# First blocks loaded whole, window queries interleaved in pairs, and norm gains spread by TensorE, in an encoder layer on eight cores

### What does this kernel compute?

```python
u = rmsnorm(h, attn_norm_g)
qa, ka, va, qb, kb, vb = split(u @ w_in)
oa = global_axial_attention(qa, ka, va, q_norm_g, k_norm_g, tabs)   # 8 heads, 2 key/value heads, RoPE
ob = window_sink_attention(qb, kb, vb, rel_bias_table, sink)        # |i-j| <= 128, bias by bucket, sink logit
h = h + concatenate([oa, ob]) @ w_out
h = h + square(relu(rmsnorm(h, mlp_norm_g) @ w_up)) @ w_down        # 2048 -> 8192 -> 2048
e = rmsnorm(p @ ple_w, ple_norm_g)
h = h + sigmoid(rmsnorm(h, gate_norm_g) @ w_gate) * e
return rmsnorm(h, final_norm_g)
```

### What does the change do?

The first block of x and the first weight unit are loaded with one DMA each (before: four column parts each, interleaved). The bias lies in rows of (query, head parity) and comes with four DMAs instead of two, behind the last key/value unit instead of behind unit 9; `h`, `p`, `valid` and the sinks come later too, the rotary tables and the gains of q and k some units later. The sinks come straight in the layout that is used. The queries are transposed with the identity by `transpose` instead of multiplied with `turn`, and the copies out of PSUM, two for each half instead of one, put the window queries in reversed order with the two heads interleaved. The mean square of the core's own tokens is taken from that of all tokens (two small products) instead of from `h`, so one pass of ScalarE over `h` falls away. Four idle matmuls are added behind the first two transposes. `ple_norm_g` and `final_norm_g` come as two rows of 4 KB each, which a product with a row of ones spreads over 64 partitions each, in PSUM; ScalarE copies them back.

```diff
-            for k in range(CB):
-                part = slice(k * P, (k + 1) * P)
-                sp.dma_start(raw[:, 0, :].rearrange("p (t c) -> p t c", t=TT)[:, :, part], x_v[:, :, part]).then_inc(first_x_in[k], 16)
-                sp.dma_start(raw_of(0)[:, cols(k)], weights[0, :, cols(k)]).then_inc(first_w_in[k], 16)
-                if k == 1:
-                    load_bias_parts()
+            sp.dma_start(raw[:, 0, :].rearrange("p (t c) -> p t c", t=TT), x_v[:, :, cols(0)]).then_inc(first_x_in[0], 16)
+            sp.dma_start(raw_of(0), weights[0]).then_inc(first_w_in[0], 16)
             load_x(1)
+            load_bias_parts()
...
-                for s in range(2):
-                    skewed = bass.AP(tensor=bias_scratch.tensor, offset=s * PITCH + REL0 - OWN0 - (TOK - 1),
-                                     ap=[[1, TOK], [2 * PITCH, HEADS // 2], [1, BAND]])
-                    sp.dma_start(bias[rows(s), :, :], skewed).then_inc(bias_in, 16)
+                for n in range(HEADS // 2):
+                    skewed = bass.AP(tensor=bias_scratch.tensor, offset=2 * n * PITCH + REL0 - OWN0 - (TOK - 1),
+                                     ap=[[1, TOK], [PITCH, 2], [1, BAND]])
+                    sp.dma_start(bias[:, n, :], skewed).then_inc(bias_in, 16)
...
-                if u == 9:
-                    load_bias()
-                if u == 11:
+                if u == 16:
                     sp.dma_start(cos[:, :, :], c_cos.rearrange("(t p) c -> p t c", p=P)).then_inc(consts_in["rope"], 16)
+                if u == 17:
                     sp.dma_start(sin[:, :, :], c_sin.rearrange("(t p) c -> p t c", p=P)).then_inc(consts_in["rope"], 16)
-                if u == 12:
+                if u == 18:
...
-                if u == 13:
+                if u == U_OUT - 1:
+                    load_bias()
+                    logits = bass.AP(tensor=sink_logits.tensor, offset=0, ap=[[0, TOK], [1, 2], [1, HEADS - 1]])
+                    sp.dma_start(sink[:, :], logits).then_inc(consts_in["sinks"], 16)
+                    sp.dma_start(valid[:, :], c_valid.to_broadcast([P, BAND])).then_inc(consts_in["valid"], 16)
+                if u == U_OUT + 6:
                     load_folded(h, x[OWN0:OWN0 + TOK, :], "h")
...
-                if u == 18:
+                if u == U_OUT + 7:
                     sp.dma_start(p_tok[:, :], p).then_inc(consts_in["p"], 16)
...
                 if u == late:
-                    load_folded(gate, ple_norm_g.to_broadcast([TOK, D]), "ple_g")
-                    load_folded(final_gain, final_norm_g.unsqueeze(0).to_broadcast([TOK, D]), "final_g")
+                    for s in range(2):
+                        first, cut = slice(s * TOK, s * TOK + 1), slice(s * FOLD, (s + 1) * FOLD)
+                        sp.dma_start(gate[first, :], ple_norm_g[:, cut]).then_inc(consts_in["ple_g"], 16)
+                        sp.dma_start(final_gain[first, :], final_norm_g.unsqueeze(0)[:, cut]).then_inc(consts_in["final_g"], 16)
...
+            def keep_warm(n):
+                for i in range(n):
+                    pe.matmul(bank[rows(i % 2), 0, :], zeros[:, 0:TOK], zeros[:, :].unsqueeze(1).to_broadcast([P, CB, P]), start=True, stop=True)
...
             transpose_x(0)
             transpose_x(1)
+            keep_warm(WARM_UP // 2)
...
-                    norm_sum(N_X, 1)
...
                         unit(q_unit(n), B_Q, xt[:, n, OWN0:OWN0 + TOK], n == 0, n == KT - 1)
+                        if n == KT - 3:
+                            pe.wait_ge(x_mean, 1)
+                            for s in range(2):
+                                last = pe.matmul(bank[rows(s), B_NORM, 0:1], ident[:, 0:TOK], x_ms[:, OWN0 // P:OWN0 // P + 1],
+                                                 start=True, stop=True)
+                            last.then_inc(norm_mm, 1)
...
-                        last = pe.matmul(bank[:, B_Q[half], n * P:(n + 1) * P], q_tok[:, head * HD:(head + 1) * HD], turn[:, 0:2, :],
-                                         start=True, stop=True)
+                        last = pe.transpose(bank[:, B_Q[half], n * P:(n + 1) * P], q_tok[:, head * HD:(head + 1) * HD], ident[:, :])
...
+            def widen(gain_rows, name, turns):
+                pe.wait_ge(ones_ready, 1)
+                pe.wait_ge(consts_in[name], 32)
+                if turns:
+                    pe.wait_ge(gain_wide, 2 * turns)
+                for s in range(2):
+                    for b in range(2):
+                        first = slice(s * TOK, s * TOK + 1)
+                        last = pe.matmul(bank[rows(s), B_DOWN[b], :], ones[first, :], gain_rows[first, cols(b)], start=True, stop=True)
+                last.then_inc(gain_mm, 1)
...
+                    if c == 0 and k == FB // 2 + 1:
+                        widen(gate, "ple_g", 0)
+                    if c == 0 and k == FB // 2 + 4:
+                        widen(final_gain, "final_g", 1)
...
-                if k == KT - 3:
-                    act.wait_ge(consts_in["h"], 32)
-                    act.activation(junk[:, :], h[:, :], ACT.Square, accum_out=sumsq[:, N_X, 0:1]).then_inc(h_squared, 1)
...
-            act.activation(qt_half(0), q_bank(0), ACT.Copy).then_inc(qt_act, 1)
+            for window in range(2):
+                act.activation(qt_part(0, window), q_part(0, window), ACT.Copy).then_inc(qt_act, 1)
...
+            for turn_, wide in enumerate((gate, final_gain)):
+                act.wait_ge(gain_mm, turn_ + 1)
+                for b in range(2):
+                    act.activation(wide[:, cols(b)], bank[:, B_DOWN[b], :], ACT.Copy).then_inc(gain_wide, 1)
```

More of the change, by code:

```diff
@@ L164, in build @@
         final_gain = sb("final_gain", [P, FOLD], f32)
-        qt = sb("qt", [P, 2, HEADS, TOK], f32, at=at)
+        qt = sb("qt", [P, 2, HEADS * TOK], f32, at=at)
         kat = sb("kat", [P, KVH, SEQ], f32, at=at)
@@ L190, in build @@
         fold_sum = sb("fold_sum", [P, P], f32)
-        turn = sb("turn", [P, 4, TOK], f32)
+        turn = sb("turn", [P, 2, TOK], f32)
         norm_g = sb("norm_g", [P, 3, KT], f32)
         table = sb("table", [BUCKETS, HEADS], f32)
-        sinks = sb("sinks", [P, HEADS], f32)
-        sink = sb("sink", [P, HEADS // 2], f32)
+        sink = sb("sink", [P, HEADS - 1], f32)
         p_tok = sb("p_tok", [TOK, D_PLE], f32)
@@ L200, in build @@
         zeros = sb("zeros", [P, P], f32)
+        ones = sb("ones", [P, TOK], f32)
         junk = sb("junk", [P, FOLD], bf16)
@@ L226, in build @@
         slot_in = [sem(f"slot_in{s}") for s in range(SLOTS)]
-        first_x_in, first_w_in = ([sem(f"first_{a}_in{b}") for b in range(CB)] for a in "xw")
+        first_x_in, first_w_in = ([sem(f"first_{a}_in")] for a in "xw")
         last_in = [sem(f"last_in{b}") for b in range(CB)]
@@ L230, in build @@
                                                  "h", "final_g", "ple_g")}
+        ones_ready, gain_mm, gain_wide = sem("ones_ready"), sem("gain_mm"), sem("gain_wide")
         zeros_ready, fold_ready, power_ready, turn_ready = sem("zeros_ready"), sem("fold_ready"), sem("power_ready"), sem("turn_ready")
@@ L236, in build @@
                                                             sem("bias_ready"))
-        sink_ready, tables_ready = sem("sink_ready"), sem("tables_ready")
+        tables_ready = sem("tables_ready")
         h_squared, norm_mm, norm_mean, norm_ready = sem("h_squared"), sem("norm_mm"), sem("norm_mean"), sem("norm_ready")
@@ L281, in tr_bank, with q_part, qt_part @@
             return bank[:, B_TR[half], :].rearrange("p (j s n) -> p j s n", j=FB // 2, s=2)
+        def q_part(half, window):
+            return bank[:, B_Q[half], :].rearrange("p (j s n) -> p j s n", j=HEADS // 2, s=2)[:, :, window, ::-1 if window else 1]
+        def qt_part(half, window):
+            t = qt[:, window, half * COLS // 2:(half + 1) * COLS // 2]
+            return t.rearrange("p (i n s) -> p i s n", i=2, s=2) if window else t.rearrange("p (j n) -> p j n", n=TOK)
         @block.sync
@@ L330, in _ @@
                     store_bias()
-                if u == 9:
-                    load_bias()
-                if u == 11:
+                if u == 16:
                     sp.dma_start(cos[:, :, :], c_cos.rearrange("(t p) c -> p t c", p=P)).then_inc(consts_in["rope"], 16)
+                if u == 17:
                     sp.dma_start(sin[:, :, :], c_sin.rearrange("(t p) c -> p t c", p=P)).then_inc(consts_in["rope"], 16)
-                if u == 12:
+                if u == 18:
                     sp.dma_start(qk_gain[:, 0, :], q_norm_g.to_broadcast([P, HD])).then_inc(consts_in["qk_g"], 16)
                     sp.dma_start(qk_gain[:, 1, :], k_norm_g.to_broadcast([P, HD])).then_inc(consts_in["qk_g"], 16)
-                if u == 13:
+                if u == U_OUT - 1:
[4 more added lines that the diff above has]
+                if u == U_OUT + 6:
                     load_folded(h, x[OWN0:OWN0 + TOK, :], "h")
-                if u == 16:
```

(67 more changed lines are left out.)

### What does the profiler show before the change?

One profiled execution on the slowest core, in us unless ns is written; L12 is line 12 of the kernel. 1 busy time (PEld: TensorE's weight loads), 2 busy tenths in 40 slices (PEclk: granted clock), 3 DMA queues, 4 the chain that ended last, 5 costly groups with the idle time before them and its releaser, 6 DMA issues.

```text
span 641.3 us, 4911 instructions; the slowest of 8 cores (629.7 to 641.3 us)
## 1 busy us (share of the span) xinstructions
PE 487.0 (76%) x2018; PEld 197.2 (31%) x2018; DVE 96.4 (15%) x176; ACT 86.9 (14%) x208; POOL 17.4 (3%) x23
## 2 busy tenths in 40 slices
PE   8999979799999999866667666666666667666763
PEld 4464555588343333211112111112111112112111
DVE  4242256663401000000000000000000000001002
ACT  3241335472310002000000000001000001001002
POOL 0000222100000000000000000000000000000001
PEclk9998898889888889899999999999999999999897
DMA  7999999974899999999999999999999999999981
GB/s 171 344 331 288 268 358 343 340 272 190 250 331 323 342 339 349 346 348 332 338 346 345 344 346 326 345 342 347 346 336 333 344 347 349 346 323 343 343 300 39
DMA packets 35126, 203.55 MB, mean 317 GB/s; under 512 B 4144, under 2 KB 8304, under 8 KB 11552
## 3 DMA queue, kind: packets, MB, share of 16 engines
q1 hardware_dynamic: 34944, 202.98, 93.8%
q10 hardware_dynamic: 160, 0.26, 0.1%
HBM read 202.68 MB, written 0.54 MB: 317 GB/s over the span
## 4 chain that ended last, share of the span: by engine, by line
DMA 58%; PE 21%; DVE 1%; ACT 1%; issue 0%; POOL 0%; SPq 0%; POOLq 0%; DVEq 0%; ACTq 0%
DMA raw<-in_weights 37%; PE bank L421 13%; DMA raw_late<-in_weights 11%; DMA raw_last<-in_weights 10%; PE bank L443 1%; PE bank L446 1%; PE bank L449 1%; PE bank L542 1%; PE bank L523 1%; PE bank L531 1%; PE bank L500 0%; SPq L289 0%; PE bank L533 0%; ACT junk L692 0%; POOL q_rstd L406 0%
## 5 line engine op out<-in xcount | busy, mean ns | idle before, releaser
L421 PE MATMUL bank<-raw,act_b 128*64 128x512 f32 x416 | 105.0, 632 | 36.6 <-DMA raw<-in_weights 35.7
L421 PE MATMUL bank<-raw,act_a 128*64 128x512 f32 x368 | 91.0, 623 | 36.9 <-DMA raw<-in_weights 36.6
L421 PE MATMUL bank<-raw_late,act_a 128*64 128x512 f32 x200 | 50.6, 630 | 24.7 <-DMA raw_late<-in_weights 24.4
L421 PEld LDWEIGHTS bank<-raw,act_b 128*64 128x64 f32 x416 | 28.0, 141 | 104.5 <-issue 62.2
L421 PE MATMUL bank<-raw_late,act_b 128*64 128x512 f32 x176 | 43.1, 615 | 16.8 <-DMA raw_late<-in_weights 16.8
L421 PEld LDWEIGHTS bank<-raw,act_a 128*64 128x64 f32 x368 | 24.2, 140 | 102.0 <-DMA raw<-in_weights 63.6
L1020 DVE TENSOR_SCALAR y<-bank,rstd 128x512 f32<-128x512 f32 x4 | 3.0, 750 | 289.3 <-PE bank L421 289.3
L792 ACT ACTIVATE y<-bank,rstd 128x512 f32<-128x512 f32 x4 | 2.8, 688 | 313.8 <-PE bank L421 313.8
L443 PE MATMUL bank<-w_hi,x_hi 128*128 128x512 f32 x112 | 35.8, 438 | 5.5 <-ACT w_hi L658 5.5
L421 PE MATMUL bank<-raw,xt 128*64 128x512 f32 x128 | 34.4, 688 | 3.8 <-DMA raw<-in_weights 3.8
L446 PE MATMUL bank<-w_lo,x_hi 128*128 128x512 f32 x112 | 32.7, 410 | 0.8 <-DVE w_lo L834 0.8
(11 more groups left out here) (137 smaller groups left out, 258.5 us busy)
## 6 DMA issues: line engine op xcount, KB each, us to landing
raw<-in_weights SPq DMA_DIRECT2D x122, 1024.0 KB, 32.8
raw_late<-in_weights SPq DMA_DIRECT2D x48, 1024.0 KB, 33.3
raw_last<-in_weights SPq DMA_DIRECT2D x14, 1024.0 KB, 33.2
raw<-in_x SPq DMA_DIRECT2D x3, 1024.0 KB, 15.2
raw<-in_weights SPq DMA_DIRECT2D x8, 256.0 KB, 14.9
raw<-in_x SPq DMA_DIRECT2D x4, 256.0 KB, 5.6
bias<-bias_scratch SPq DMA_DIRECT2D x2, 384.0 KB, 9.2
h<-in_x SPq DMA_DIRECT2D x2, 256.0 KB, 13.4
```

The costliest lines, as they stand in the source:

```text
L421: last = pe.matmul(bank[rows(b // 2), banks[b % 2], :], act, raw_of(u)[:, cols(b)], start=start, stop=stop)
```

### How long did it take before?

| | before |
| --- | --- |
| median of 3 runs | 642.89 us (642.67 to 646.98) |
| profiled execution | 643.08 us, span 641.3 us |
| TensorE busy | 487.0 us (76%) |
| VectorE busy | 96.4 us (15%) |
| ScalarE busy | 86.9 us (14%) |
| GpSimd busy | 17.4 us (3%) |
| moved by DMA | 203.55 MB, mean 317 GB/s |
| chain that ended last | DMA 58%, TensorE 21% |
| cores | 629.7 to 641.3 us, granted clock 0.931 to 0.970 |

### What was predicted before the run?

Limits in turn: weights just in time for TensorE, TensorE's pace to the end of the second key/value pass, then the weight stream at 342 GB/s. Sum: 642.9 - 3.1 - 4.0 - 1.5 = 634.3 us, range 629 to 641 us.

### What happened to the run time?

The kernel now needs 0.98% less time.

| | before | changed |
| --- | --- | --- |
| median | 642.89 us (641.01 to 646.98, 21 runs) | 636.67 us (634.86 to 647.5, 21 runs) |
| ratio, 95% interval | | 0.9902 (0.9884 to 0.992) |
| profiled execution | 643.08 us, span 641.3 us | 641.63 us, span 639.8 us |
| moved by DMA | 203.55 MB, 35126 packets | 202.52 MB, 32830 packets |

A forecast was written before the change was run, and what follows sets the result against it.

The forecast's parts named there:

- two of three terms: From 642.9 us the sum took off 3.1 (gain bytes), 4.0 (fewer early TensorE waits) and 1.5 us (query transposes).
- The bytes of the gains: Behind the attention, where the DMA engines are full: 1.05 MB less at 342 GB/s, 3.1 us less.
- The start: Up to the keys and values: 6.5 of 8.1 us of TensorE's waits gone, less late start and clock, 4.0 us net.
- The late first product: At the kernel's beginning: the first product may wait for its whole block, about 2 us more.
- the whole first blocks: In the first loads: packets four times as long, so the queue gets several microseconds ahead.
- The queries: On TensorE's path: eight transposes at 1.3 us for 16 passes at 3.11; doubled copies return perhaps 0.3; 1.5 us summed.
- The granted clock: In the early stretch: denser TensorE work loses some of the gain to the granted clock, say 0.5 us.
- The spreading of the gains by TensorE (eight small products): Eight matmuls that spread the gains fall where TensorE has a backlog of loaded blocks: no cost.

### Why was the prediction right, and which of its terms were not?

The prediction said 634.3 us, faster by 8.6; the kernel took 636.7 us, faster by 6.2. The main cause is the one that was forecast for two of three terms: fewer waits of TensorE before the second key/value pass, which begins 9.5 us earlier on the die at the high clock, and fewer and longer packets behind it, 4.1 us. With only the small loads put back at their old places the second pass began 6.7 to 7.0 us later, and the time was 642.8 us beside 644.4 us of the kernel before on that chip. But the sizes and one sign were off, and that the total came near is in part luck.

- **The bytes of the gains: 3.1 us forecast, for 16 KB of norm gains loaded instead of 1 MB of repeated rows.** Too small. From the end of the second pass to the end, the mean over the cores fell from 474.0 to 469.9 us, and with the gains loaded wide again it was 475.3 us instead of 470.1 to 470.3 us: 4.1 to 5.2 us. The step that failed is the rate at which the bytes were priced, 342 GB/s, that of the weights. The gains came in packets of 4096 bytes, which took 271 to 278 ns each on their DMA engine, where a weight packet of 8192 bytes took 380 to 382 ns; 256 of them over 16 engines are 4.3 to 4.4 us (an estimate from these figures).
- **The start: 6.5 us of waits gone, 2 us later first product, 0.5 us to the clock, net 4.** Too small, and the wrong part got half of the credit. The late first product came as forecast (13.8 against 11.3 us on core 6). On core 2, whose 8.1 us of waits for weights and for ScalarE's rounded weights were priced, the second pass began 6.9 us earlier at the same granted clock (0.89); on core 6, where 12.7 us of waits fell to the 1.1 us in front of the second pass, 10.2 us earlier; on the four cores of die 1 9.5 us earlier on average. As to the cause: the whole first blocks, which the prediction counted on for several microseconds of lead, brought 1.1 to 1.7 us, no more than the cores differ (second pass at 97.4 us with the first blocks in four parts again, 95.7 to 96.3 us with whole ones); the 1.5 MB of bias, h, valid and p, moved from in front of the query weights to behind them, brought 6.4 to 7.0 us (102.7 us with all the small loads early again). With only the rotary tables and the gains of q and k early it began at 95.4 us.
- **The queries: 1.5 us less, for eight transposes instead of sixteen products.** The wrong sign. The eight are shorter, 1.94 us instead of 3.11 to 3.75 (1.3 us were forecast from transposes at a granted clock of 1.00, that is 2.4 GHz; these ran at 0.50, 1.2 GHz, behind a wait of 4.96 us), but what TensorE waits in front of them grew more. The failed step is that only TensorE's own passes were priced and the chain of VectorE and GpSimd in front of them was taken for unchanged, though the change moves GpSimd's addition over the bias to the place behind the norm of the queries. That addition now starts together with VectorE's last pass over the queries and stretches it from 1.22 to 4.36 us. With the addition held back until the first products of probabilities and values were done the pass took 1.22 us again, and TensorE reached the queries' transposition 3.2 us sooner behind the begin of the second pass. Another 1.8 us of waits in this stretch on core 6 (for the keys that VectorE hands over and for ScalarE's rounded weights: 3.35 instead of 1.57 us) fit a TensorE that has caught up with its feeders; no run separates them. According to the Trainium skill, page "SBUF — State Buffer", section "Summary: rules for kernel authors", when VectorE has two inputs in SBUF and a GpSimd instruction reads SBUF at the same time, the second to issue "fully blocks" until the first is through. The trace agrees: GpSimd's addition ran from 112.94 to 116.35 us, VectorE's pass was issued at 113.07 and ended at 117.43 us, 1.08 us behind it.
- **The granted clock: 0.5 us lost to denser work.** Not in this form: on core 2 it was 0.89 up to the second pass before and after. What was missed is that the waits had hidden a lower clock. Before, die 0 (0.88 to 0.89) and die 1 (0.96 to 0.98) began the second pass at the same time, 106.2 and 106.6 us; without the waits it is 97.1 us at 0.96, 100.7 us at 0.89 and 107.3 us at 0.81. The time is that of the slowest of eight cores: on die 1 the mean span fell by 10.4 us, the time by 6.2 us, and in 20 of the 21 executions of the changed kernel the slowest core was on die 0, mostly at 0.93 to 0.95, while die 1 was done some 6 us earlier. Behind the start it goes on: within one execution, cores at 0.80 to 0.83 took 42.9 us from the queries' transposition to the window keys', cores at 0.95 took 38.4 us.
- **The spreading of the gains by TensorE (eight small products): nothing.** Right. On core 6 the two groups of passes (2.04 and 1.87 us) run at 208 and 216 us, and the rest of the span is shorter than before.

The ledger of core 6, in us: begin of the second pass -10.2; from there to the queries' transposition +4.8; from there to the window keys -2.3 (of which 1.8 are the shorter transposition); rest of the span -5.9; together -13.6, as the spans say (640.9 to 627.3). The forecast total was near the measured one because the terms that were too small (start, bytes) and those that were missed (the addition on GpSimd, the clock of the slowest core) partly cancel, which nothing in the prediction foresaw.

Open: how much of the gain the slowest core keeps is 6.2 us on one chip and 8.7 us on another (ratios 0.9902 and 0.9847); one traced execution of each kernel does not tell how often a core falls to which clock. Nor was it tried which of the four late loads matters most, or what is left of the 4 us by which the second pass begins earlier than before even with the small loads early (102.7 against 106.6 us, on different chips); the addition on GpSimd, which cost TensorE 2.1 us there, is part of it.

### What carries over to other kernels?

Order a shared queue by the time of use: 1.5 MB of small loads that were used much later cost the engine just fed in time 6 to 7 us, while 0.64 MB of tables in the same place cost nothing that was seen, so try groups apart. When an instruction of GpSimd is moved, look at what VectorE does in those microseconds; 3.4 us of work off the path can cost the path 3.1 us, and one wait that puts it where VectorE is ahead takes that back. Price a load by what packets of its length took, and not by the rate of the longest. And price a change on a core of each die: waits can hide a lower clock, and a core at the lower clock has less to gain when they go.

### What did the runs show of the hardware that was not expected?

- In a queue that is full, packets of 4096 bytes took 255 to 278 ns of a DMA engine on average and packets of 8192 bytes 380 to 382 ns (kernel before, and gains loaded wide): some 15 to 16 against 21.5 bytes per ns. One row repeated over 64 partitions (271 and 278 ns) was hardly slower than rows of their own (255 and 271 ns).
- A pass of VectorE that meets a long instruction of GpSimd waits for nearly all of it; three different passes did: 3.95 us instead of 0.68 (w_lo, before), 4.36 instead of 1.22 (q_tok, changed), 3.14 instead of 0.56 (x_lo, addition later), with GpSimd's addition at 3.41 to 3.71 us each time.
- Before the change a granted clock of 0.88 instead of 0.97 cost nothing up to 106 us, since waits for weights filled the difference; after it 0.89 instead of 0.96 cost 3.6 us by then, and 0.81 10.2 us.
